# Gate rows of a hybrid decoder layer: transposing spread columns instead of transposing, copying and multiplying, and the last output tile finished in two halves

## The chip, the cores and the metric

One Trainium2 chip, all 8 cores, one launch. Each core does one prompt sequence (2048 tokens) and 16 sample sequences (8 tokens each, 128 rows together). The metric is the device time of the slowest core, in microseconds.

## What is computed

One decoder layer, for every token row x with 1024 features (the reference, cut to what matters):

```
mod = silu(c) @ w_ada + b_ada                 # per sequence: sh1, sc1, g1, sh2, sc2, g2
h  = rmsnorm(x, norm_pre_mix) * (1 + sc1) + sh1
zq, zf, zi, zg, zu, zv = split(h @ w_in)
m  = concat(hgrn2(zq, zf, zi, zg, state), gmlp(zu, zv)) @ w_out
x  = x + g1 * rmsnorm(m, norm_post_mix)
h2 = rmsnorm(x, norm_pre_ffn) * (1 + sc2) + sh2
f  = (silu(h2 @ w_gate) * (h2 @ w_up)) @ w_down
y  = x + g2 * rmsnorm(f, norm_post_ffn)
```

`mod` differs by sequence, not by token. All tokens of the core's prompt share one set (sequence 0 of 17 on the core); the 128 sample rows have 16 sets, each repeated for 8 rows.

## The kernel before

**Tiles and stages.** Tokens go in tiles of 128 rows: tiles 1 to 16 are the prompt, tile 0 the samples. A setup stage loads weights and makes the first part of `mod`. Then come rounds 8 to 24, in which the mixer runs (the list `PE_ORDER` from `pe_order()`, lines 107 to 165, writes TensorE's order out by hand; the other engines' programs walk the same rounds). The FFN starts inside rounds 21 to 24 with 16 units, and goes on in the list `REST`: 28 units of gate and up projections for tiles 1 to 8. A unit (`gate_up`, L596) is 16 matmuls of 128x512 into two PSUM banks; ACT takes silu of one (L880), DVE multiplies (L1240). After that `down` (L614) makes tiles 1 to 8, the units of the second half (tiles 9 to 16 and 0) follow, and `down` for these ends the kernel, with tile 0, the samples, last. Weights of units and of `down` are loaded by the POOL queue (L1525, L1601) some units ahead; the SP queue moves x and y.

**The modulation.** `Gs` (128 x 6 x 8 x 17) holds `mod` with features down the partitions: section, feature block c, sequence. Where it scales tiles whose tokens lie along the free axis it is used as it is. The gates g1 and g2 are needed the other way, as rows: `Gbc[:, 0, :]` holds the prompt's gate, the same 1024 numbers on all 128 partitions, and `Gbc[:, 1, :]` the samples' gates, one row per token. There are four such fills: n=0 (g1, prompt, in round 9), n=1 (g1, samples), n=2 (g2, prompt), n=3 (g2, samples). Each takes four steps that wait for one another:

- `gate_rows` on PE (key `gr`, L575 to L579): 8 transposes of `Gs[:, 4 + n // 2, c, :]` (128x17) into 17 rows of `pp[3]`, PSUM banks 6 and 7;
- `gate_rows` on ACT (L860): a copy of the 17 rows to SBUF (`mt`, or `xS` for n=3);
- `gate_rows_spread` on PE (key `gb`, L581 to L586): two float32 products with a selecting matrix, `selP` (row 0 to all partitions) or `selS` (row 1 + p // 8 to partition p), again into `pp[3]`;
- `gate_rows_spread` on ACT (L869): a copy of `pp[3]` to `Gbc`.

The dictionary `AFTER_UNIT` (L49) sets where they stand in `REST`: gr 1 after its unit 2, gb 1 and gr 2 after unit 3, gb 2 after unit 4, gr 3 after unit 9, gb 3 after unit 10. `pp[3]` is one buffer, so gr 2 waits until ACT has copied gb 1 away. It is also the buffer of `project_out` (key `wo`).

The FFN's scale and shift for the prompt, as rows in `xa[:, 3]` and `xa[:, 2]`, are made by `spread` (key `bc`, L588 to L594) in rounds 19 and 20: 8 float32 products of a column of `Gs`, read 128 times by a step of 0, with the identity; ACT copies them (L884).

**The end of a tile.** `out_square` on ACT (L838 to L843, through `square`, L724) sums the squares of the tile's 1024 columns into `ssm`; `out_rstd` on POOL makes rm from it in two instructions (L1398, L1400); `post_norm` on DVE (L1208) multiplies the PSUM tile by rm and `Gbc` into `mt`; `residual` on POOL (L1503) adds the x1 tile in `xr`; SP stores `xr` (L1780). `mt` and rm are single, so each step waits for the last tile's.

Of the kernel before, what the change touches and what calls it, by code (L numbers as in the profile page):

```python
# [6 lines left out]
F32 = mybir.dt.float32  # L7
# [41 lines left out]
AFTER_UNIT = {0: [("biasS",), ("sc", 0), ("spt", 0)], 1: [("o", 0)], 2: [("gr", 1)], 3: [("gb", 1), ("gr", 2)], 4: [("gb", 2)],  # L49
              6: [("wo", 0)], 9: [("gr", 3)], 10: [("gb", 3)], 11: [("tS", "S2", 0), ("tS", "S2", 1)]}  # L50
# [53 lines left out]
def pe_order():  # L104
# [8 lines left out]
    for R in ROUNDS:  # L113
# [6 lines left out]
        if R == 9:  # L120
            out.append(("gr", 0))
# [14 lines left out]
        if R == 9:  # L136
            out += [("gb", 0), ("q",) + gh]
# [38 lines left out]
def build_nc():  # L176
# [17 lines left out]
    with ExitStack() as es:  # L194
# [31 lines left out]
        selP = T("selP", [17, 128], F32); selS = T("selS", [17, 128], F32); Rep8 = T("Rep8", [8, 128], F32)  # L226
# [8 lines left out]
        ssm = T("ssm", [128, 1], F32); rm = T("rm", [128, 1], F32)  # L235
# [33 lines left out]
        grow = [mt, mt, mt, xS]  # L269
# [32 lines left out]
        e_con = Ev("pool_const", ["ones", "ident", "Mc", "identb", "selP0", "selP", "selS", "Rep8", "onesb", "nhalf", "PK1", "S0", "vst"])  # L302
# [10 lines left out]
        e_gr = Ev("pe_grow", range(4)); e_grc = Ev("act_grow", range(4)); e_gb = Ev("pe_gbc", range(4)); e_gbc = Ev("act_gbc", range(4))  # L313
# [14 lines left out]
        s_y = [Ev("st_y%d" % k, [i for i in YO if xbuf["y", i] == k], 16) for k in range(2)]  # L328
# [45 lines left out]
        for u in UNITS:  # L374
# [11 lines left out]
                  "gr": lambda n: e_grc.by(n), "gb": lambda n: e_gbc.by(n), "bc": lambda n: e_bcc.by(n),  # L386
# [4 lines left out]
        for key in PE_ORDER:  # L391
# [23 lines left out]
            if nm in ("wo", "gr", "gb", "bc"):  # L415
# [25 lines left out]
        def pe_program(e):  # L441
# [176 lines left out]
            def down(i):  # L618
# [5 lines left out]
                for half in range(2):  # L624
                    for j in range(NJ):
                        if half == 0 and i in (1, 9):
                            e.wait_ge(*l_wd[j // 2].all())
# [4 lines left out]
            for key in PE_ORDER:
# [65 lines left out]
                elif nm == "gb":  # L698
                    gate_rows_spread(key[1])
                else:  # L700
                    {"sc": scores, "spt": spatial, "ds": state_step, "o": outputs,
                     "bc": spread, "wo": project_out, "gr": gate_rows, "dn": down}[nm](key[1])

        def act_program(e):
# [133 lines left out]
            def out_square(kind, i):  # L838
# [4 lines left out]
                square((e_msq, (kind, i)), pr[:, :], D, 1 / 32, ssm[:])  # L843
# [9 lines left out]
            def gate_rows(n):  # L853
                e.wait_ge(*e_gr.by(n))
# [7 lines left out]
            def gate_rows_spread(n):  # L862
                e.wait_ge(*e_gb.by(n))
# [48 lines left out]
            for R in ROUNDS:  # L912
# [5 lines left out]
                if R == 9:  # L918
                    gate_rows(0)
# [16 lines left out]
                if R == 9:  # L936
                    gate_rows_spread(0)
# [31 lines left out]
            for n, u in enumerate(REST):  # L969
# [28 lines left out]
            for i in DOWN[1]:  # L998
                out_square("d", i)

        def dve_program(e):
# [185 lines left out]
            def post_norm(kind, i):  # L1187
                e.wait_ge(*e_rm.by((kind, i)))
                smp = 1 if i == 0 else 0
                if kind == "m":  # L1190
# [174 lines left out]
            for i in DOWN[1]:  # L1365
                post_norm("d", i)

        def pool_program(e):
# [123 lines left out]
            def out_rstd(kind, i):  # L1492
# [3 lines left out]
                rstd(rm[:], ssm[:], 1, e_rm.at((kind, i)))  # L1496

            def residual(kind, i):
# [134 lines left out]
            for i in DOWN[1]:  # L1633
                out_rstd("d", i)
                residual("d", i)

        def sp_program(e):
# [129 lines left out]
            for n, i in enumerate(YO):  # L1767
# [12 lines left out]
                e.dma_start(out=ys if i == 0 else yp_t[i - 1], in_=xr[:, xbuf["y", i], :]).then_inc(*s_y[xbuf["y", i]].at(i))  # L1780
# [83 lines left out]
```

## Time and profile before

| what | us |
|---|---|
| median of 3 runs | 958.18 (942.89 to 1054.59) |
| the profiled execution, its own time | 938.99 |
| its span on the slowest core, core 3 | 937.5 |
| spans of the 8 cores | 918.8 to 937.5 |
| busy PE, DVE, ACT, POOL on core 3 | 827.1, 421.0, 298.3, 363.9 |

The profiled execution lasts 938.99 us, 1.5 us more than the span from the first to the last instruction of core 3. A time inside the span counts from its first instruction. In the timeline a row is: start, duration, engine, line, operation, output<-inputs, shapes, count, and in brackets the idle time ahead of it with what ended it. In the chain of waits a row is: start, duration, and the work that the end of the kernel was waiting for then.

### The profile page before, as it was taken

What the parts mean: (1) busy time and instruction counts of PE and PEld (TensorE: products, weight loads), DVE (VectorE), ACT (ScalarE), POOL (GpSimd) and SP (SyncE); (2) the same over time, 40 slices, a digit from 0 to 9 for tenths busy, and PEclk for the clock granted to TensorE, in tenths of its full rate; (3) what the DMA queues carried; (4) which work ended last, traced back from release to release, by engine and by line L of the source; (5) the groups of instructions that cost most, each with busy time, mean ns of one, the idle gap of its engine ahead of it and who ended that gap; (6) DMA issues with size and microseconds to landing.
All of it is one profiled execution on the core that took longest, in us unless ns stands there. A gap on an engine that the chain in (4) does not pass through costs nothing.

```text
span 937.5 us, 15273 instructions; the slowest of 8 cores (918.8 to 937.5 us)
## 1 busy us (share of the span) xinstructions
PE 827.1 (88%) x4836; PEld 417.8 (45%) x4836; DVE 421.0 (45%) x630; ACT 298.3 (32%) x614; POOL 363.9 (39%) x456
## 2 busy tenths in 40 slices
PE   0496859896899897778999999999999999999994
PEld 0442524453454465334444444444455555554442
DVE  1175457984989976876531412133322222221111
ACT  2252444563457455433222311122111111110100
POOL 3122445764668776734230631234411111002332
PEclk9798879998999998999999999999999999999998
DMA  8999683698445338699887697646554444301322
GB/s 180 172 171 191 109 207 63 133 188 166 100 108 168 86 80 201 161 251 230 210 156 129 110 163 121 136 147 190 165 88 69 68 70 68 61 1 55 125 90 90
DMA packets 80655, 123.69 MB, mean 132 GB/s; under 512 B 44337, under 2 KB 44465, under 8 KB 79938
## 3 DMA queue, kind: packets, MB, share of 16 engines
q0 software_dynamic: 20528, 49.82, 33.7%
q1 hardware_dynamic: 60050, 72.89, 27.1%
q8 instruction: 42, 0.69, 0.3%
q14 instruction: 35, 0.29, 0.1%
HBM read 139.86 MB, written 22.81 MB: 174 GB/s over the span
## 4 chain that ended last, share of the span: by engine, by line
PE 60%; DMA 18%; DVE 10%; issue 5%; POOL 3%; ACT 2%; SPq 1%; POOLq 0%; DVEq 0%; ACTq 0%
PE pp L461 38%; PE pp L629 17%; DMA xa<-xp 5%; DMA wI<-w_in 4%; DMA ktok<-kf 3%; PE pp L492 2%; DVE Pi L1100 2%; DMA x1d<-xr 2%; DVE xa L1030 1%; DMA Gbc<-s 1%; DMA o_vp<-Pi 1%; DMA o_ss<-Gbc 1%; DVE Pb L1078 1%; DVE Sst L1146 1%; DMA tg<-s 1%
## 5 line engine op out<-in xcount | busy, mean ns | idle before, releaser
L461 PE MATMUL pp<-hT,qk 128*128 128x512 bf16 x880 | 201.8, 384 | 3.0 <-DVE Gbc L1231 1.2
L461 PEld LDWEIGHTS pp<-hT,qk 128*128 128x128 bf16 x880 | 85.8, 99 | 104.1 <-issue 10.9
L461 PE MATMUL pp<-wI,hT 128*128 128x512 bf16 x512 | 117.1, 383 | 4.7 <-DVE qk L1117 3.3
L724 ACT ACTIVATE junk<-pp 128x128 bf16<-128x128 f32 (+1 forms) x102 | 53.6, 525 | 206.7 <-PE pp L629 135.6
L1208 DVE SCALAR_TENSOR_TENSOR mt<-pp,rm,Gbc 128x1024 f32<-128x1024 f32 x34 | 42.5, 1251 | 123.6 <-POOL rm L1400 123.6
L1503 POOL TENSOR_TENSOR xr<-mt,xr 128x1024 f32<-128x1024 f32 x34 | 82.7, 2431 | 34.9 <-DVE mt L1208 32.6
L1240 DVE TENSOR_TENSOR wI<-Pi,pp 128x512 bf16<-128x512 f32 x45 | 30.9, 687 | 124.7 <-ACT Pi L880 124.7
L1240 DVE TENSOR_TENSOR wI<-Pb,pp 128x512 bf16<-128x512 f32 x43 | 29.6, 687 | 114.4 <-ACT Pb L880 114.4
L461 PEld LDWEIGHTS pp<-wI,hT 128*128 128x128 bf16 x512 | 50.2, 99 | 66.9 <-issue 10.0
L461 PE MATMUL pp<-wO,oabT 128*128 128x512 bf16 x272 | 65.6, 397 | 8.2 <-DMA oabT<-oab 6.4
L1525 POOL DMA_DIRECT2D qk<-w_gate x33 | 18.6, 564 | 136.2 <-PE pp L461 136.2
L880 ACT ACTIVATE Pi<-pp 128x512 f32<-128x512 f32 (+1 forms) x55 | 29.6, 539 | 130.2 <-PE pp L461 130.1
L1398 POOL TENSOR_SCALAR rm<-ssm 128x1 f32<-128x1 f32 x34 | 9.3, 274 | 152.0 <-ACT junk L724 151.1
L629 PE MATMUL pp<-vx,wI 128*128 128x512 bf16 x288 | 67.4, 379 | 0.0
L880 ACT ACTIVATE Pb<-pp 128x512 f32<-128x512 f32 (+1 forms) x55 | 29.0, 527 | 118.3 <-PE pp L461 118.3
L492 PE MATMUL pp<-hT,wI 128*128 128x512 bf16 x256 | 63.3, 397 | 1.0 <-DVE vx L1164 1.0
L629 PE MATMUL pp<-wO,wI 128*128 128x512 bf16 x256 | 60.5, 379 | 0.0
L1100 DVE RECIPROCAL Pi<-Pb 128x512 f32<-128x512 f32 x17 | 56.8, 3344 | 4.8 <-DMA o_vp<-Pi 4.8
L651 PE MATMUL pp<-ident,xa 128*128 128x128 f32 x160 | 28.1, 331 | 32.5 <-DVE xa L1030 24.9
L461 PEld LDWEIGHTS pp<-wO,oabT 128*128 128x128 bf16 x272 | 26.8, 101 | 40.9 <-issue 14.4
L629 PEld LDWEIGHTS pp<-vx,wI 128*128 128x128 bf16 x288 | 28.2, 98 | 34.0
L724 ACT ACTIVATE junk<-xa 128x1024 bf16<-128x1024 f32 x32 | 33.7, 1054 | 27.6 <-DMA xa<-xp 25.3
(256 smaller groups left out, 1264.1 us busy)
## 6 DMA issues: line engine op xcount, KB each, us to landing
x1d<-xr SPq DMA_DIRECT2D x17, 512.0 KB, 3.9
xr<-x1d SPq DMA_DIRECT2D x17, 512.0 KB, 3.7
qk<-w_gate POOLq DMA_DIRECT2D x33, 256.0 KB, 5.4
xa<-xp SPq DMA_DIRECT2D x16, 512.0 KB, 19.2
xr<-xp SPq DMA_DIRECT2D x16, 512.0 KB, 4.7
xa<-x1d SPq DMA_DIRECT2D x16, 512.0 KB, 5.0
yp<-xr SPq DMA_DIRECT2D x16, 512.0 KB, 2.6
qk<-w_up POOLq DMA_DIRECT2D x22, 256.0 KB, 6.6
```

Source lines behind the costliest of these rows:

```text
L461: i_ = e.matmul(out, lhsT=lhs(kc), rhs=rhs(kc), start=(kc == 0), stop=(kc == 7))
L492: i_ = e.matmul(out, lhsT=head_w(kind, h, kc), rhs=hT[:, buf_of(g), kc, :], start=(kc == 0), stop=(kc == 7))
L629: i_ = e.matmul(pr[:, half * 512:(half + 1) * 512], lhsT=act_at(j, part, c0, 128), rhs=wd_at[j][:, half * 512:(half + 1) * 512], start=(j ...
L651: i_ = e.transpose(out=out[:, t * 128:(t + 1) * 128], in_=xa[:, t, c * 128:(c + 1) * 128], identity=ident[:])
L724: e.activation(out=junk[:, 0:n], in_=src, func=AF.Square, scale=scale, accum_out=acc).then_inc(*out_ev[0].at(out_ev[1]))
L880: e.activation(out=tf[n % 2][:, 0:w], in_=bank(fills["gu", u][0][0])[:, 0:w], func=AF.Silu).then_inc(*e_si.at(u))
L1030: e.tensor_scalar(out=xa[:, t, :], in0=xa[:, t, :], scalar1=rp[:, k, t:t + 1], scalar2=None, op0=ALU.mult).then_inc(*e_xs.at((p, t)))
L1100: e.reciprocal(out=Pi[:], in_=Pb[:]).then_inc(*e_Pi.at((g, h)))
L1208: e.scalar_tensor_tensor(out=mt[:], in0=pr[:, :], scalar=rm[:, 0:1], in1=Gbc[:, smp, :], op0=ALU.mult, op1=ALU.mult).then_inc(*e_mt.at((ki ...
L1240: e.tensor_tensor(out=act_at(u[1], u[2], 0, n), in0=tf[k % 2][:, 0:n], in1=bank(fills["gu", u][0][1])[:, 0:n], op=ALU.mult).then_inc(*e_ac ...
L1503: e.tensor_tensor(out=xr[:, b, :], in0=mt[:], in1=xr[:, b, :], op=ALU.add).then_inc(*(e_x1 if kind == "m" else e_y).at(i))
L1525: e.dma_start(out=ring[k % NRING], in_=(w_gate if w == "gate" else w_up)[j]).then_inc(*l_blk[k % NRING].at((sg_, j, w)))
```

## The change

The four gate fills lose the 17-row detour. For the prompt (n=0, 2) PE transposes column 0 of `Gs`, read 128 times by a step of 0, straight into `pp[3]`: every one of 128 rows is then the gate. For the samples (n=1, 3) ACT first writes a wide copy in SBUF, each of the 16 columns repeated 8 times (128x1024), into `mt` or `xS`, and PE transposes its 8 blocks. `Gbc` is copied from `pp[3]` as before. `spread` does its 8 products as transposes. `selP` and its two memsets go. In `REST` the fills stand after units 3, 4 and 10, in round 9 where gb 0 stood.

The last tile (tile 0 of `down`) is finished in halves of 512 columns: the first half's squares are taken when its 22 matmuls are done, the second's at the end; POOL adds the two sums and makes rm; DVE scales both halves, one after the other; POOL adds the residual of the first half and DVE that of the second; SP stores two halves.

```diff
-AFTER_UNIT = {0: [("biasS",), ("sc", 0), ("spt", 0)], 1: [("o", 0)], 2: [("gr", 1)], 3: [("gb", 1), ("gr", 2)], 4: [("gb", 2)],
-              6: [("wo", 0)], 9: [("gr", 3)], 10: [("gb", 3)], 11: [("tS", "S2", 0), ("tS", "S2", 1)]}
+AFTER_UNIT = {0: [("biasS",), ("sc", 0), ("spt", 0)], 1: [("o", 0)], 3: [("gs", 1)], 4: [("gs", 2)],
+              6: [("wo", 0)], 10: [("gs", 3)], 11: [("tS", "S2", 0), ("tS", "S2", 1)]}
...
-        if R == 9:
-            out.append(("gr", 0))
...
-            out += [("gb", 0), ("q",) + gh]
+            out += [("gs", 0), ("q",) + gh]
...
-        grow = [mt, mt, mt, xS]
+        gwide = {1: mt, 3: xS}
...
-            def gate_rows(n):
-                take("gr", n)
-                e.wait_ge(*md_done(2 if n < 2 else 5))
+            def gate_spread(n):
+                take("gs", n)
+                if n % 2 == 1:
+                    e.wait_ge(*e_gx.by(n))
+                else:
+                    e.wait_ge(*md_done(2 if n < 2 else 5))
                 for c in range(8):
-                    i_ = e.transpose(out=pp[3][0:17, c * 128:(c + 1) * 128], in_=Gs[:, 4 + n // 2, c, :], identity=ident[:])
-                i_.then_inc(*e_gr.at(n))
-
-            def gate_rows_spread(n):
-                take("gb", n)
-                e.wait_ge(*e_grc.by(n))
-                for half in range(2):
-                    i_ = e.matmul(pp[3][:, half * 512:(half + 1) * 512], lhsT=(selP if n % 2 == 0 else selS)[:], rhs=grow[n][0:17, half * 512:(half + 1) * 512], start=True, stop=True)
-                i_.then_inc(*e_gb.at(n))
+                    src = bc(Gs[:, 4 + n // 2, c, 0:1], [[0, 128]]) if n % 2 == 0 else gwide[n][:, c * 128:(c + 1) * 128]
+                    i_ = e.transpose(out=pp[3][:, c * 128:(c + 1) * 128], in_=src, identity=ident[:])
+                i_.then_inc(*e_gs.at(n))
...
-                    i_ = e.matmul(pp[3][:, c * 128:(c + 1) * 128], lhsT=bc(Gs[:, 2 + n, c, 0:1], [[0, 128]]), rhs=ident[:], start=True, stop=True)
+                    i_ = e.transpose(out=pp[3][:, c * 128:(c + 1) * 128], in_=bc(Gs[:, 2 + n, c, 0:1], [[0, 128]]), identity=ident[:])
...
+                    if half == 0 and i == YO[-1]:
+                        i_.then_inc(*e_dn.at("half"))
...
+            def last_squares(i):
+                pr = pp[fills["dn", i][0][0] // 2]
+                e.wait_ge(*e_rm.by(norm_before("d", i)))
+                e.wait_ge(*e_dn.by("half"))
+                square((e_msq, "half"), pr[:, 0:512], 512, 1 / 32, ssm[:, 0:1])
+                e.wait_ge(*e_dn.by(i))
+                square((e_msq, ("d", i)), pr[:, 512:1024], 512, 1 / 32, ssm[:, 1:2])
...
-            def gate_rows(n):
-                e.wait_ge(*e_gr.by(n))
+            def gate_wide(n):
+                e.wait_ge(*md_done(2 if n == 1 else 5))
                 if n == 3:
                     e.wait_ge(*e_on.by(0))
                     e.wait_ge(*e_ob.by(0))
                 else:
-                    e.wait_ge(*(e_suD.by("wr") if n == 0 else e_x1.by(16) if n == 1 else e_gb.by(1)))
-                e.activation(out=grow[n][0:17, :], in_=pp[3][0:17, :], func=AF.Copy).then_inc(*e_grc.at(n))
+                    e.wait_ge(*e_x1.by(16))
+                e.activation(out=gwide[n][:].rearrange("p (c j i) -> p c j i", c=8, i=8), in_=bc(Gs[:, 4 + n // 2, 0, 1:2], [[17, 8], [1, 16], [0, 8]]), func=AF.Copy).then_inc(*e_gx.at(n))
...
                 elif n == 2:
-                    gate_rows(1)
+                    gate_wide(1)
                 elif n == 3:
-                    gate_rows_spread(1)
-                    gate_rows(2)
+                    gate_spread(1)
                 elif n == 4:
-                    gate_rows_spread(2)
+                    gate_spread(2)
...
                 elif n == 9:
-                    gate_rows(3)
+                    gate_wide(3)
                     norm_squares("S2")
                 elif n == 10:
-                    gate_rows_spread(3)
+                    gate_spread(3)
...
+            def last_norm(i):
+                e.wait_ge(*e_rm.by(("d", i)))
+                e.wait_ge(*e_y.by(YO[-2]))
+                e.wait_ge(*e_gbc.by(3))
+                pr = pp[fills["dn", i][0][0] // 2]
+                b = xbuf["y", i]
+                for half, ev in ((0, "half"), (1, ("d", i))):
+                    cs = slice(half * 512, (half + 1) * 512)
+                    e.scalar_tensor_tensor(out=mt[:, cs], in0=pr[:, cs], scalar=rm[:, 0:1], in1=Gbc[:, 1, cs], op0=ALU.mult, op1=ALU.mult).then_inc(*e_mt.at(ev))
+                e.wait_ge(*l_xr[b].by(("y", i)))
+                e.wait_ge(*e_mt.by(("d", i)))
+                e.tensor_tensor(out=xr[:, b, 512:1024], in0=mt[:, 512:1024], in1=xr[:, b, 512:1024], op=ALU.add).then_inc(*e_y2.at(i))
...
-            e.memset(selP[:], 0.0).then_inc(*e_con.at("selP0"))
-            e.wait_ge(*e_con.by("selP0"))
-            e.memset(selP[0:1, :], 1.0).then_inc(*e_con.at("selP"))
...
+            def last_rstd(i):
+                e.wait_ge(*e_msq.by(("d", i)))
+                e.wait_ge(*e_mt.by(norm_before("d", i)))
+                k = e_pe.n
+                e.tensor_scalar(out=rm[:], in0=ssm[:, 0:1], scalar1=ssm[:, 1:2], scalar2=EPS, op0=ALU.add, op1=ALU.add).then_inc(*e_pe.at(k))
+                e.wait_ge(*e_pe.by(k))
+                e.tensor_tensor(out=rm[:], in0=rm[:], in1=nhalf[:, 0:1], op=ALU.pow).then_inc(*e_rm.at(("d", i)))
+
+            def last_residual(i):
+                b = xbuf["y", i]
+                e.wait_ge(*l_xr[b].by(("y", i)))
+                e.wait_ge(*e_mt.by("half"))
+                e.tensor_tensor(out=xr[:, b, 0:512], in0=mt[:, 0:512], in1=xr[:, b, 0:512], op=ALU.add).then_inc(*e_y.at(i))
...
-                e.dma_start(out=ys if i == 0 else yp_t[i - 1], in_=xr[:, xbuf["y", i], :]).then_inc(*s_y[xbuf["y", i]].at(i))
+                if i == YO[-1]:
+                    e.dma_start(out=ys[:, 0:512], in_=xr[:, xbuf["y", i], 0:512]).then_inc(*s_y[xbuf["y", i]].at("half"))
+                    e.wait_ge(*e_y2.by(i))
+                    e.dma_start(out=ys[:, 512:1024], in_=xr[:, xbuf["y", i], 512:1024]).then_inc(*s_y[xbuf["y", i]].at(i))
+                else:
+                    e.dma_start(out=yp_t[i - 1], in_=xr[:, xbuf["y", i], :]).then_inc(*s_y[xbuf["y", i]].at(i))
```

## Rows read from the trace of the kernel before

**Rows 1.** Spans and clocks of two cores, the slowest and the fastest.
```profile
core 3: 937.5 us, clock 0.960
core 4: 918.8 us, clock 0.972
```

**Rows 2.** Chain of waits through the gate fills of REST, and after them.
```profile
488.94 0.87 PE pp L578 x8
489.81 3.45 PE pp L461 x16
493.27 1.92 PE pp L585 x4
495.38 1.03 ACT Gbc L869
496.76 1.59 PE pp L578 x8
498.35 4.58 PE pp L461 x16
502.93 1.91 PE pp L585 x4
...
537.25 55.41 PE pp L461 x256
```

**Rows 3.** PE by stretches: length, busy time, granted clock, DMA share, GB/s.
```profile
498.00:499.00 1.00, 1.00 (x5) 0.50 1.17 213
```

**Rows 4.** Chain of waits in round 18: 8 transposes of 128x128 float32.
```profile
329.67 0.87 PE pp L643 x8
```

**Rows 5.** Timeline of PE and DVE in rounds 19 and 20.
```profile
348.80 1.95 PE L593 MATMUL pp<-ident,Gs 128*128 128x128 f32 x16
...
364.95 3.35 DVE L1100 RECIPROCAL Pi<-Pb 128x512 f32<-128x512 f32 x1 [4.84 <-DMA o_vp<-Pi]
...
369.77 3.75 PE L593 MATMUL pp<-ident,Gs 128*128 128x128 f32 x16 [5.69 <-DVE mt L1208]
```

**Rows 6.** Timeline around the samples' transposes in REST.
```profile
532.86 0.74 DVE L1021 TENSOR_SCALAR mt<-xr,rS 128x1024 f32<-128x1024 f32 x1
...
535.30 1.04 PE L643 MATMUL pp<-ident,mt 128*128 128x128 f32 x8
...
537.25 1.02 PE L461 MATMUL pp<-hT,qk 128*128 128x512 bf16 x4 [0.92 <-DVE wI L1240]
```

**Rows 7.** Timeline of round 9, around the gate fill n=0.
```profile
147.23 0.63 ACT L829 ACTIVATE Sbf<-Sst 128x512 bf16<-128x512 f32 x1 [1.14 <-DVE Sst L1146]
147.77 1.01 ACT L869 ACTIVATE Gbc<-pp 128x1024 f32<-128x1024 f32 x1
...
149.24 3.61 PE L461 MATMUL pp<-wO,oabT 128*128 128x512 bf16 x16 [1.82 <-ACT Gbc L869]
```

**Rows 8.** Timeline of POOL's start.
```profile
2.34 0.19 POOL L1375 MEMSET selP<- 17x128 f32 x1
```

**Rows 9.** Timeline of the last tile, from its last matmul to its store.
```profile
925.91 1.02 ACT L724 ACTIVATE junk<-pp 128x1024 bf16<-128x1024 f32 x1 [8.38 <-PE pp L629]
...
928.43 1.28 DVE L1208 SCALAR_TENSOR_TENSOR mt<-pp,rm,Gbc 128x1024 f32<-128x1024 f32 x1 [8.28 <-POOL rm L1400]
930.22 2.34 POOL L1503 TENSOR_TENSOR xr<-mt,xr 128x1024 f32<-128x1024 f32 x1 [2.03 <-DVE mt L1208]
932.64 0.34 SPq L1780 DMA_DIRECT2D ys<-xr  x1
```

**Rows 10.** Groups by line and shape: count, busy us, mean ns, idle before.
```profile
L724 ACT ACTIVATE junk<-pp 128x128 bf16<-128x128 f32 x68 | 18.7, 276 | 20.3 <-PE pp L541 10.5 <-PE pp L546 4.2 <-PE pp L543 0.8
...
L1164 DVE SCALAR_TENSOR_TENSOR vx<-tg,pp 128x512 bf16<-128x512 f32 x16 | 11.0, 687 | 5.4 <-ACT tg L823 5.4
```

**Rows 11.** DMA issues by line: count, size, us from issue to landing.
```profile
ys<-xr SPq DMA_DIRECT2D x1, 512.0 KB, 2.6
```

**Rows 12.** Chain of waits in the middle of the mixer rounds.
```profile
201.72 14.90 DMA x1d<-xr
```

More of the change, by code:

```diff
@@ L225, in build_nc @@
         colv = T("colv", [128, 128], F32)
-        selP = T("selP", [17, 128], F32); selS = T("selS", [17, 128], F32); Rep8 = T("Rep8", [8, 128], F32)
+        selS = T("selS", [17, 128], F32); Rep8 = T("Rep8", [8, 128], F32)
         Esel = T("Esel", [128, 17], F32)
@@ L234, in build_nc @@
         sso = T("sso", [128, 4], F32); ro = T("ro", [128, 4], F32)
-        ssm = T("ssm", [128, 1], F32); rm = T("rm", [128, 1], F32)
+        ssm = T("ssm", [128, 2], F32); rm = T("rm", [128, 1], F32)
         bns = T("bns", [128, 6], F32); bna = T("bna", [128, 2], F32); rl = T("rl", [128, 1], F32)
@@ L327, in build_nc @@
         s_x1 = [Ev("st_x1_%d" % k, [i for i in TO if xbuf["x", i] == k], 16) for k in range(2)]
-        s_y = [Ev("st_y%d" % k, [i for i in YO if xbuf["y", i] == k], 16) for k in range(2)]
+        s_y = [Ev("st_y%d" % k, [i for i in YO[:-1] if xbuf["y", i] == k] + (["half", YO[-1]] if xbuf["y", YO[-1]] == k else []), 16) for k in range(2)]
         x1_stored = lambda i: s_x1[xbuf["x", i]].by(i)
@@ L363, in build_nc @@
         e_sds = Ev("pe_sds", range(NSAMP)); e_sn1 = Ev("dve_sn1", range(NSAMP)); e_sn2 = Ev("dve_sn2", range(NSAMP)); e_oic = Ev("act_oi", [0])
-        e_wo = Ev("pe_out", TO); e_dn = Ev("pe_down", YO)
+        e_wo = Ev("pe_out", TO); e_dn = Ev("pe_down", YO[:-1] + ["half", YO[-1]])
         xseq_n = [("m", i) for i in TO] + [("d", i) for i in YO]
-        e_msq = Ev("act_msq", xseq_n)
+        e_msq = Ev("act_msq", xseq_n[:-1] + ["half", xseq_n[-1]])
         e_rm = Ev("pool_rm", xseq_n)
-        e_mt = Ev("dve_mt", xseq_n)
-        e_x1 = Ev("pool_x1", TO); e_y = Ev("pool_y", YO)
+        e_mt = Ev("dve_mt", xseq_n[:-1] + ["half", xseq_n[-1]])
+        e_x1 = Ev("pool_x1", TO); e_y = Ev("pool_y", YO); e_y2 = Ev("dve_y2", [YO[-1]])
         e_gu = Ev("pe_gu", UNITS); e_si = Ev("act_silu", UNITS); e_ac = Ev("dve_act", UNITS)
@@ L385, in build_nc @@
                   "ds": lambda i: e_st.by(i), "o": lambda i: e_on.by(i), "wo": lambda i: e_mt.by(("m", i)), "dn": lambda i: e_mt.by(("d", i)),
-                  "gr": lambda n: e_grc.by(n), "gb": lambda n: e_gbc.by(n), "bc": lambda n: e_bcc.by(n),
+                  "gs": lambda n: e_gbc.by(n), "bc": lambda n: e_bcc.by(n),
                   "adq": lambda sec, k: e_mq.by((sec, k, 0))}
@@ L414, in build_nc @@
                 continue
-            if nm in ("wo", "gr", "gb", "bc"):
+            if nm in ("wo", "gs", "bc"):
                 bs = [6, 7]
@@ L697, in pe_program @@
                     gate_up(key[1])
-                elif nm == "gb":
-                    gate_rows_spread(key[1])
                 else:
                     {"sc": scores, "spt": spatial, "ds": state_step, "o": outputs,
-                     "bc": spread, "wo": project_out, "gr": gate_rows, "dn": down}[nm](key[1])
+                     "bc": spread, "wo": project_out, "gs": gate_spread, "dn": down}[nm](key[1])
         def act_program(e):
@@ L858, in gate_rows, with gate_spread @@
                 else:
-                    e.wait_ge(*(e_suD.by("wr") if n == 0 else e_x1.by(16) if n == 1 else e_gb.by(1)))
-                e.activation(out=grow[n][0:17, :], in_=pp[3][0:17, :], func=AF.Copy).then_inc(*e_grc.at(n))
-            def gate_rows_spread(n):
-                e.wait_ge(*e_gb.by(n))
+                    e.wait_ge(*e_x1.by(16))
+                e.activation(out=gwide[n][:].rearrange("p (c j i) -> p c j i", c=8, i=8), in_=bc(Gs[:, 4 + n // 2, 0, 1:2], [[17, 8], [1, 16], [0, 8]]), func=AF.Copy).then_inc(*e_gx.at(n))
+            def gate_spread(n):
+                e.wait_ge(*e_gs.by(n))
                 if n == 1:
@@ L917, in act_program @@
                     forget(*gh)
-                if R == 9:
-                    gate_rows(0)
                 for j in seqs[0:1]:
@@ L936, in act_program @@
                 if R == 9:
-                    gate_rows_spread(0)
+                    gate_spread(0)
                 if x is not None and R < EARLY:
@@ L997, in act_program @@
                     silu(u)
-            for i in DOWN[1]:
+            for i in DOWN[1][:-1]:
                 out_square("d", i)
+            last_squares(YO[-1])
         def dve_program(e):
@@ L1198, in post_norm @@
                         e.wait_ge(*e_gbc.by(1))
-                        e.wait_ge(*e_gb.by(2))
+                        e.wait_ge(*e_gs.by(1))
                 elif i == 1:
@@ L1364, in dve_program @@
                     product(u)
-            for i in DOWN[1]:
+            for i in DOWN[1][:-1]:
                 post_norm("d", i)
+            last_norm(YO[-1])
         def pool_program(e):
@@ L1495, in out_rstd @@
                     e.wait_ge(*e_mt.by(norm_before(kind, i)))
-                rstd(rm[:], ssm[:], 1, e_rm.at((kind, i)))
+                rstd(rm[:], ssm[:, 0:1], 1, e_rm.at((kind, i)))
             def residual(kind, i):
@@ L1632, in pool_program @@
                 blocks_upto(2 * NJ + 2 * j + NRING)
-            for i in DOWN[1]:
+            for i in DOWN[1][:-1]:
                 out_rstd("d", i)
                 residual("d", i)
+            last_rstd(YO[-1])
+            last_residual(YO[-1])
         def sp_program(e):
```

6 lines of the change are left out of this document (3 added, 3 removed).

## The prediction

> **What bounds the kernel now.** I read the spans of the cores first [rows 1]: core 3 is the slowest and sets the time, 937.5 us, and the profiled execution adds 1.5 us to that (938.99). So every sum below is made on core 3. Then the page's busy table: PE 88% of the span, no other engine half. A share says nothing about where a microsecond is worth something, so I went on to the chain of waits, which has two parts. Up to about 480 us, the chain changes engine every microsecond or two, with long waits for DMAs in it [rows 12]: PE there often stands waiting, and work taken off PE is worth little. From the last units of the sample states on it is PE, piece after piece, to the end of the last matmul [rows 2]: 256 matmuls in 55.41 us after 537 us are 216 ns each, which is 512 columns at 2.4 GHz, with no gap. In this second part a microsecond of PE is a microsecond of the kernel. Three of the four gate fills stand in it, one stands in the first part. Behind the last matmul comes a tail in which one operation waits for the other [rows 9].
>
> **The gate fills in REST, part by part.** The chain shows gr 1 at 488.94, one unit of 16 matmuls (3.45 us), gb 1 (1.92), then a wait to 496.76, in which ACT copies `pp[3]` to `Gbc` (1.03 and its semaphores), gr 2 (1.59), the next unit (4.58), and gb 2 to 502.93 + 1.91 = 504.84 [rows 2]. From 488.94 to 504.84 are 15.90 us, of which two units at the pace of the first are 6.90. The detour costs 9.00 us. This holds more than the instructions (0.87 + 1.92 + 1.91 and another 0.87): PE has no other work while ACT copies (496.76 - 495.19 = 1.57 us), and behind that pause the granted clock is 0.50, its 1.2 GHz level [rows 3], so gr 2 and the unit take 1.59 + 4.58 instead of 0.87 + 3.45, 1.85 us more.
>
> After the change PE does 8 transposes behind unit 3 and 8 behind unit 4. The trace has 8 float32 transposes of 128x128 at 0.87 us [rows 4]; the columns read with a step of 0 are not in the trace as transposes, but as the stationary operand of `spread`, where 16 passes took 1.95 us, 0.122 each [rows 5]. So 8 cost 0.87 to 0.98 if a transpose is one pass, and 1.95 if the repeated read made it two passes like the product. I take 0.87, the same operation and shape: 2 x 0.87 = 1.74, a gain of 7.26 (7.04 at 0.98 each; 5.1 if both took two passes).
>
> Does a new wait replace the one that goes? Fill 2 must wait until ACT has copied fill 1 out of `pp[3]`, but unit 4 (3.45 us) now lies between them and the copy takes 1.0. Fill 1 waits for ACT's wide copy, which ACT starts behind silu of unit 2, 0.2 + 0.6 us after that unit; unit 3 gives it 3.45 us for a copy of about 1.0. What is queued behind the wide copy on ACT is silu of unit 3, which can't start before that unit's end either. If a copy were late, PE would wait its length, 1 us for each of the two.
>
> Fill 3: gr 3 and gb 3 stand behind units 9 and 10 in the same way as the first pair, 0.87 + 1.91 = 2.78, and no unit between is slowed. They become 0.87: gain 1.91. What is late next here is the samples' norm: DVE scales its rows up to 532.86 + 0.74 = 533.60, and PE transposes them at 535.30 [rows 6], a slack of 1.70 us; PE arrives 1.91 us earlier, so it may wait 0.2 us, or with semaphores 0.5. But behind these transposes PE waits 0.92 us anyway for DVE's product of unit 11, whose banks the next unit needs [rows 6]. That hides it, so I count 0; without that cover it is 0.5.
>
> Sum for REST: 7.26 + 1.91 = 9.17 us, on the path, since PE has no gap from there to the last matmul. The weights must then arrive 9 us sooner. Their loads are issued by POOL when units end, so they move along with PE; no matmul of the stretch after 505 us waits for a DMA. I count 0, with the whole 9.17 as the far end (second rival).
>
> **The gate fill in round 9 and `spread`: worth nothing.** In round 9 PE loses 8 transposes of 0.87 and two products of 1.92, and gets one fill of 0.87: 1.9 us less work. But `wo` of tile 1 starts at 149.24, behind ACT's copy to `Gbc`, and this started at 147.77 because ACT does the copy of the state (147.23) first, which waited for DVE [rows 7]. DVE's order is not touched. PE's wait of 1.82 us becomes 3.7, and `wo` starts at the same time. ACT also loses its 17-row copy of 1.01 us, ahead of work that waits for PE and DVE. Bounds: a gain of 0; a loss if the longer pause costs the clock: `wo`'s 3.61 us at half the clock, 3.6. `spread` 0 in round 19 (1.95 us to 0.98) runs beside a DVE and POOL chain that ends in the store of `vrows`, and DVE stands 4.84 us for that store at 364.95 [rows 5]. `spread` 1 in round 20 (3.75 us, as it runs after a pause of 5.69) could lose half, 1.9, but it waits for DVE's `mt` itself, and what follows on the chain is DVE and POOL. I count 0 for each; the ends are 0 and a gain of 1.0 and 1.9.
>
> The setup loses two memsets of 0.19 [rows 8] ahead of POOL's first loads. They start up to 0.5 us earlier and share the DMA with x, which was issued before them: 0, from -0.5 to +0.5.
>
> **The tail.** Now, from `mt`'s start at 928.43, the add ends at 930.22 + 2.34 = 932.56, 4.13 us later; the store lands 2.6 us after its issue [rows 9, 11].
> - The last squares shrink from 1024 columns to 512. By the row of 128 columns (0.276) and that of 1024 (1.02) a straight line gives 0.60 [rows 9, 10]: 0.42 gained. The first half's squares are done some 4 us before.
> - rm keeps its two instructions: 0.
> - DVE scales a half in 0.69 [rows 10], POOL starts the first half's add 0.5 later, as it does now, and takes half of 2.34, 1.17, or up to 2.34 if DVE's add beside it slows it. So 2.4 to 3.5 after `mt`'s start. DVE's two scalings and its add are 3 x 0.69 + 0.2 = 2.3, so the first store waits for POOL, and the second for nothing but SP. Gain at the first store's issue: 0.6 to 1.8.
> - The second store is issued 0.4 to 0.5 behind the first (0.34 for an issue) and moves half the bytes: it lands 1.9 to 2.6 after its issue against 2.6, so 0.25 gained to 0.5 lost.
>
> Sum 0.5 to 2.5; I take 1.6, near the middle, with POOL slowed a little.
>
> **The sum.** 9.17 + 1.6 = 10.8, so 938.99 - 10.8 = 928.2, I say 928. The profiled execution is below the median shown (958.18) and all three runs (942.89 the lowest), so against that run the same gain would read 932.
>
> **A rule against it.** In the rows, 8 transposes of gr 1 are followed by a unit at 3.45 us, full pace [rows 2]: they did not cost the clock. The Trainium skill ("TensorE: Matmul & The Clock Gate", Part 4: PE-mode transpose) says that transposes don't count as PE activity for the clock the way matmuls do. By that rule more transposes in place of products would hold PE at the low level; it is the third rival below.
>
> **The rivals.**
> 1. A slow core is unlucky once more: slower than before. On core 3 the chain waited 14.90 us for one x1 store in the mixer rounds [rows 12]; core 4 is done 18.7 us earlier with the same work [rows 1]. If the shorter fill in round 9 and the loads that begin sooner shift the transfers so that the slowest core meets two such waits on its chain: 928.2 + 14.9 = 943. It decides from 10.8 us on, and two more give 958. For it: the spread of the cores. Against it: `wo` in round 9 starts when it did, so the transfers behind it are paced as before. The mirror image, core 3 spared that wait, gives 913 to 917.
> 2. Something else ends last in REST: the weights or the samples' norm take up what PE gives. All 9.17 lost: 937.4. Against it: no wait of PE for a load there.
> 3. The clock falls behind each fill, as the rule has it. Its price is read from gr 2 and its unit: 1.85 us for each of three, 5.6 together: 934. Against it: gr 1, and the transposes of round 18, 8 in 0.87 [rows 4].
> 4. The change doesn't do what it says: repeated columns are transposed in two passes. Two fills read them so in all, only n=2 in REST: 1.1 lost, 929; with all three fills at 1.95, 931.5.
> 5. PE's shorter work in rounds 9, 19 and 20 is worth something: up to 1.0 + 1.9 more, 925, and with the whole of round 9, 923.
>
> **How the numbers follow.** Forecast 0.60, from 925 to 932 by its own bounds (REST 8.8 to 9.2, tail 0.5 to 2.5, clock in round 9 up to 3.6); rival 1 0.07 and its mirror 0.06; rival 2 0.07; rival 3 0.08; rival 4 0.05; rival 5 0.07. From 919 to 943 I hold all but the mirror and the far part of rival 1; the lowest run shown above the profiled execution (3.9 us) fits in, too. 2% of the time before, about what a measurement of this kernel can tell from no change, is 19 us: below 920 is only the mirror and a little of rival 5, 0.08; above 958 only rival 1 twice, 0.03.
>
> **What would show it.** In the profile after, behind gate fills 1 and 2: 8 transposes in 0.87 each, the unit between them at 3.45, no wait of PE for ACT's `Gbc` copy and a granted clock of 1.0; from unit 3's start to fill 2's end 8.6 us. Fill 3 at 0.87, and the pause behind the samples' transposes still under 1 us. In round 9 the same pause ended by ACT's copy, only longer. From the start of the last squares to the span's end some 10.0 us instead of 937.5 - 925.9 = 11.6. The forecast is wrong if PE waits anew in REST, if a fill takes near 2 us, or if the slowest core reaches REST at a time more than 5 us from core 3's.

## The result and the profile after

The changed kernel takes 939.43 us (median of 20 runs, 935.15 to 1027.53) where the kernel before took 945.94 (median of 20) in the same session: a ratio of 0.9941 [0.9918, 0.9965], some 5.6 us less. The ratio, and every mean span below, leaves out executions in the chip's slower state (2 of the 20 of the changed kernel), so it is not the quotient of the two medians. The forecast was 10.8 less, 928, with a range from 919 to 943. The profiled execution took 937.39 us.

Spans of two cores of the kernel after, against [rows 1]. The slowest core is another one than before.
```profile
core 0: 917.6 us, clock 0.965
...
core 2: 935.8 us, clock 0.953
```

So I don't compare two slowest cores, but the same stretches on all eight. Four marks cut a core's span: the first matmul of the samples' bias in `REST`, the first matmul of `down`, the last one, and the end.

| stretch, mean of 8 cores, us | before | after | change forecast |
|---|---|---|---|
| start of the span to start of `REST` | 469.5 (459.6 to 478.3) | 475.4 (463.5 to 485.3) | 0 |
| start of `REST` to first `down` | 114.5 (114.0 to 115.4) | 108.6 (106.7 to 111.2) | -9.2 |
| `down` of the first half to the last matmul | 332.8 | 332.8 | 0 |
| last matmul to the end | 12.1 | 10.1 | -1.6 |

The tail gave more than forecast on every core, `REST` gave less, and its eight cores, alike before, now differ by 4.5 us. The stretch ahead of `REST` is 5.9 us longer, which eats most of the gain in this pair of executions. 3.7 us of that stood there ahead of `wo` of tile 1 in round 9 (by a mark explained below, DVE's scaling of `wO`: 142.3 us in the mean before, 146.0 after). The run e6 below has the code of before up to `REST`, and its profile has 145.3 and 473.3 at these two places: 3.8 of the 5.9 us are no more than the same code differs from one execution to another. What the change itself does there, in round 9, follows below.

**REST.** The timeline of PE on core 2, from the first gate fill on (columns as in [rows 6]; the end of a group of matmuls overlaps the next start, so starts are compared):
```profile
497.40 1.04 PE L580 MATMUL pp<-ident,mt 128*128 128x128 f32 x8
498.27 1.89 PE L459 MATMUL pp<-hT,qk 128*128 128x512 bf16 x8
500.00 1.89 PE L459 MATMUL pp<-hT,vst 128*128 128x512 bf16 x8
501.72 1.04 PE L580 MATMUL pp<-ident,Gs 128*128 128x128 f32 x8
502.60 1.89 PE L459 MATMUL pp<-hT,qk 128*128 128x512 bf16 x8
...
512.42 5.30 PE L459 MATMUL pp<-wO,oabT 128*128 128x512 bf16 x16 [2.75 <-DMA oabT<-oab]
...
531.37 1.04 PE L580 MATMUL pp<-ident,xS 128*128 128x128 f32 x8
532.24 3.62 PE L459 MATMUL pp<-hT,qk 128*128 128x512 bf16 x16
536.16 1.06 PE L640 MATMUL pp<-ident,mt 128*128 128x128 f32 x8 [0.30 <-DVE mt L1022]
537.65 1.89 PE L459 MATMUL pp<-hT,qk 128*128 128x512 bf16 x8 [0.42 <-DVE wI L1254]
```
The fills do what was forecast: from start to start 0.87, 0.88 and 0.87 us, the unit between the first two takes 3.45 (498.27 to 501.72), and PE waits for no copy. Fill 2 reads its columns with a step of 0 and costs no more than the others. But `wo` 0, the output projection of the sample tile, behind unit 6, waits 2.75 us for `oabT`, a wait that wasn't there, and then takes 5.30 us instead of 3.61. The chain of waits of the same core:
```profile
490.65 3.47 PE pp L459 x16
...
495.56 1.13 DVE oab L1157 x4
...
496.86 15.42 DMA oabT<-oab
512.28 0.14 issue
512.42 19.11 PE pp L459 x80
```
`oabT` is the DMA that transposes the samples' mixer output. It was as slow before. The tile `oabT` in `REST` of the kernel before, core 3:
```profile
L461 PE MATMUL pp<-wO,oabT x16: 379/379/379, 511.7 to 514.9; 128*128 128x512 bf16 x16
L1690 SPq DMA_TRANSPOSE oabT<-oab x1: 1387/1387/1387, 491.7 to 491.7; - x1
...
DMA to landing us min/median/max: 15.5/15.5/15.5
```
It was issued at 491.7, landed at 507.2, and `wo` 0 began at 511.7: a slack of 4.5 us. In both kernels it is issued 2.75 us behind the end of unit 2 (488.94 by [rows 2], 490.65 + 3.47 = 494.12 after), by way of ACT, DVE and SP, and no fill stands ahead of it; `wo` 0 stands behind units 3 to 6 and two fills, and comes 7.26 us sooner by the forecast's own sum. 7.26 - 4.5 = 2.76 us of wait; the trace shows 2.75. That these two agree so closely is chance, as they are from two cores: the slack was 3.6 to 6.4 us on the eight cores before, and the wait is 1.8 to 3.6 us after. Behind it the clock is gone, by stretches on core 2 (length; busy time of PE, of its weight loads, of DVE, ACT and POOL; granted clock, DMA share, GB/s; the first one holds all of the wait but its last 0.4 us):
```profile
507.00:512.00 5.00, 2.67 (x13) 0.98 (x11) 1.38 (x2) 0.60 (x1) 0.00 (x0) 1.00 1.11 187
...
513.00:514.00 1.00, 1.00 (x4) 0.42 (x3) 0.00 (x0) 0.00 (x0) 0.00 (x0) 0.50 0.00 0
```
Four of eight cores lose it there (`wo` 0 takes 5.30 to 6.32 us), four keep 3.61.

**Round 9.** The timeline around `wo` of tile 1, core 2, against [rows 7]:
```profile
149.78 1.27 DVE L1303 TENSOR_SCALAR wO<-wO,gnh 128x4096 bf16<-128x4096 bf16 x1
...
152.23 0.63 ACT L824 ACTIVATE Sbf<-Sst 128x512 bf16<-128x512 f32 x1 [2.24 <-DVE Sst L1147]
152.77 1.01 ACT L872 ACTIVATE Gbc<-pp 128x1024 f32<-128x1024 f32 x1
154.24 5.29 PE L459 MATMUL pp<-wO,oabT 128*128 128x512 bf16 x16 [4.06 <-ACT Gbc L872]
```
DVE's scaling of `wO` is a mark that all engines share here: `wo` starts 4.46 us behind it, as on all eight cores before (core 3: scaling at 144.78, `wo` at 149.24). So `wo` starts when it did, and PE's wait has grown, from 1.82 (core 3) to 4.06, as forecast (3.7). Behind it the granted clock is 0.50, its 1.2 GHz level, and `wo` takes 4.92 to 6.56 us on the eight cores, 5.49 in the mean, instead of 3.61:
```profile
155.00:156.00 1.00, 1.00 (x4) 0.41 (x3) 1.00 (x5) 0.00 (x0) 0.00 (x0) 0.50 0.00 0
```

**The tail.** The timeline of core 2 from the last squares, against [rows 9]:
```profile
926.26 0.60 ACT L719 ACTIVATE junk<-pp 128x512 bf16<-128x512 f32 x1 [4.06 <-PE pp L624]
...
928.44 1.41 DVE L1219 SCALAR_TENSOR_TENSOR mt<-pp,rm,Gbc 128x512 f32<-128x512 f32 x2 [7.89 <-POOL rm L1523]
929.33 1.26 POOL L1529 TENSOR_TENSOR xr<-mt,xr 128x512 f32<-128x512 f32 x1 [1.14 <-DVE mt L1219]
929.95 1.19 DVE L1222 TENSOR_TENSOR xr<-mt,xr 128x512 f32<-128x512 f32 x1
930.67 0.34 SPq L1809 DMA_DIRECT2D ys<-xr  x1
931.21 0.33 SPq L1811 DMA_DIRECT2D ys<-xr  x1
```
From the start of the squares to the span's end (935.8) are 9.5 us, 11.6 before; 10.0 had been forecast. The squares take the 0.60 forecast; POOL's half add takes 1.26, hardly slowed by DVE's add beside it, which itself takes 1.19 where 0.69 had been assumed.

### The profile page after: what moved, and what is told of

Same layout as the page of the kernel before. It is cut to its first block, busy times and chain, and to the rows that moved or that the text cites. A ratio compares the mean times of both kernels' runs of the same rounds, so it can differ in the third digit from the quotient of the medians.

```text
span 935.8 us, 15198 instructions; the slowest of 8 cores (917.6 to 935.8 us)
## 1 busy us (share of the span) xinstructions
PE 821.4 (88%) x4804; PEld 414.1 (44%) x4804; DVE 420.2 (45%) x632; ACT 296.3 (32%) x614; POOL 364.5 (39%) x454
## 4 chain that ended last, share of the span: by engine, by line
PE 60%; DMA 19%; DVE 9%; issue 5%; POOL 3%; ACT 2%; SPq 1%; DVEq 0%; POOLq 0%; ACTq 0%
PE pp L459 39%; PE pp L624 17%; DMA xa<-xp 5%; DMA wI<-w_in 4%; DMA oabT<-oab 3%; PE pp L490 2%; DMA ktok<-kf 2%; DVE Pi L1101 2%; DMA x1d<-xr 2%; DVE xa L1031 1%; DMA Gbc<-s 1%; DVE Sst L1147 1%; DMA o_vp<-Pi 1%; ACT junk L719 1%; DMA o_ss<-Gbc 1%
## 5 line engine op out<-in xcount | busy, mean ns | idle before, releaser
L459 PE MATMUL pp<-hT,qk 128*128 128x512 bf16 x880 | 199.5, 382 | 2.6 <-DVE Gbc L1245 1.7
L719 ACT ACTIVATE junk<-pp 128x128 bf16<-128x128 f32 (+2 forms) x103 | 53.7, 522 | 220.5 <-PE pp L624 134.0
L1515 POOL TENSOR_TENSOR xr<-mt,xr 128x1024 f32<-128x1024 f32 x33 | 80.4, 2438 | 33.4 <-DVE mt L1209 28.6
L459 PE MATMUL pp<-wO,oabT 128*128 128x512 bf16 x272 | 70.2, 418 | 17.1 <-DMA oabT<-oab 13.1
L1254 DVE TENSOR_TENSOR wI<-Pb,pp 128x512 bf16<-128x512 f32 x43 | 29.5, 687 | 106.7 <-ACT Pb L883 106.7
```

The costliest lines, as they stand in the source:

```text
L459: i_ = e.matmul(out, lhsT=lhs(kc), rhs=rhs(kc), start=(kc == 0), stop=(kc == 7))
L719: e.activation(out=junk[:, 0:n], in_=src, func=AF.Square, scale=scale, accum_out=acc).then_inc(*out_ev[0].at(out_ev[1]))
L1254: e.tensor_tensor(out=act_at(u[1], u[2], 0, n), in0=tf[k % 2][:, 0:n], in1=bank(fills["gu", u][0][1])[:, 0:n], op=ALU.mult).then_inc(*e_ac ...
```

## Experiments

Each was measured against the kernel before on its own chip. "Mean span" is the span averaged over the eight cores and the runs, against that of the kernel before; it is steadier than the slowest core, which changes from run to run. No ratio below lies 2% from 1; the interval of e11 alone reaches that far.

**1. `wo` 0 later.** If the wait for `oabT` is the loss in `REST`, two units more ahead of `wo` 0 give it back.
```diff
-              6: [("wo", 0)], 10: [("gs", 3)], 11: [("tS", "S2", 0), ("tS", "S2", 1)]}
+              8: [("wo", 0)], 12: [("gs", 3)], 13: [("tS", "S2", 0), ("tS", "S2", 1)]}
```
(and the same step of 2 in the lists of ACT, DVE and POOL that follow `REST`)

> The changed kernel with the output projection of the sample tile (wo 0), and the steps that follow it, two FFN units later in REST. Theory A: the gates' 9.2 us in REST were half spent on a new wait: wo 0 is reached 9 us sooner and finds the DMA that transposes its input still under way (it lands 14 to 16 us after its issue), and the pause drops the clock behind it. Then with two units (6.9 us) put between, no wait and no low clock is left there: REST (first matmul of biasS to the first of down) 105 to 106 us on every core, against 106.8 to 111.2 in the changed kernel and 114 to 115.5 before, and the time 2 to 4 us below the changed kernel's, 0.985 to 0.990 of the kernel before. Rival B: what was missing comes from the DMA traffic of the mixer rounds, not from REST: then the time stays at 0.994 of before although REST is shorter.

Measured: 0.9857 [0.9837, 0.9878], mean span -12.4. `wo` 0 takes 3.62 on all cores with no wait, and `REST` 104.8 to 104.9. The wait, its clock and the spread between cores are gone together, while the transfer itself is no faster (16.2 to 18.7 us). The time came out as theory A had it.

**2. ACT copies `Gbc` ahead of the state in round 9.** This takes PE's pause away without a change in PE's work.
```diff
+                if R == 9:
+                    gate_spread(0)
                 if m is not None:
                     state_copy(m)
-                if R == 9:
-                    gate_spread(0)
```

> The changed kernel with ACT's copy to Gbc of fill 0 (round 9) ahead of its copy of the state instead of behind it. Theory A: the shorter fill made PE's pause ahead of wo 1 4.0 us instead of 1.2 to 2.0, and the granted clock falls behind it, so wo 1 takes 4.9 to 6.6 us instead of 3.61 and the first x1 add comes 1.5 to 3 us later after the copy. With the copy first the pause is 2 to 2.6 us, wo 1 takes 3.61 on every core and starts 1.5 to 2 us sooner; the time is 1 to 4 us below the changed kernel's if the mixer rounds pass it on, the same if a DMA there ends last anyway (theory B).

Measured: 0.9909 [0.9892, 0.9925], mean span -9.1. The pause is 0.5 to 1.2 us and `wo` keeps its pace (3.61 on two cores; 4.36 on six, the pace of a clock of 0.81, of which more at the end). `REST` is still 106.9 to 112.6.

**3. Both.**

> Both edits at once: wo 0 two units later and the Gbc copy first. Theory A: REST 105 to 106 us, wo 1 at 3.61, the tail 10.1: 0.980 to 0.988 of the kernel before. Theory B: 0.994 as the changed kernel, within its interval.

Measured: 0.9854 [0.9821, 0.9887], mean span -12.8; again as **e12** on another chip:

> The kernel of the third run (wo 0 two units later, Gbc copy first) on this chip, beside the eleventh: the same two costs taken away, one of them in another way, so the same time within the intervals, 0.980 to 0.987.

Measured: 0.9851 [0.9804, 0.9898], mean span -14.6. `REST` is 104.8 to 105.4 in both. `wo` 1 takes 3.61 on all cores of e12, and on two of e3, whose other six have the 4.36 of experiment 2.

**4. Fill 0 done four times.** The same output; the pause of round 9 is filled with transposes, which tells whether they hold the clock.
```diff
-                for c in range(8):
+                for c in [k for _ in range(4 if n == 0 else 1) for k in range(8)]:
```

> The changed kernel with the 8 transposes of fill 0 in round 9 done four times over (the same output): 24 more transposes, 2.6 us, so PE's pause ahead of wo 1 falls from 4.0 to 1.4 us. If the pause is what costs the clock and transposes keep it, wo 1 takes 3.61 us on every core. If transposes don't count for the clock, as the rule has it, PE looks idle for even longer and wo 1 stays at 4.9 to 6.6. The time within 3 us of the changed kernel's either way.

Measured: 0.9922 [0.9904, 0.9940], mean span -9.0. The timeline of core 0:
```profile
139.04 3.66 PE L580 MATMUL pp<-ident,Gs 128*128 128x128 f32 x32
...
142.53 1.89 PE L490 MATMUL pp<-hT,wI 128*128 128x512 bf16 x8
...
144.54 1.01 ACT L872 ACTIVATE Gbc<-pp 128x1024 f32<-128x1024 f32 x1
146.02 3.61 PE L459 MATMUL pp<-wO,oabT 128*128 128x512 bf16 x16 [1.59 <-ACT Gbc L872]
```
3.5 us of transposes are followed by 8 products at full pace and, after a pause of 1.59, by `wo` in 3.61; so it is on each of the four cores of this run with a full clock there. A stretch of transposes did not act like a wait of that length.

**5. The change again, and its parts alone.** e5 is the changed kernel on another chip; e6 the kernel before with the tail in halves only; e7 the kernel before with only fill 0 as transposes (no `gr` 0) and `spread` as transposes; e10 with `spread` alone.

> The changed kernel, word for word, on the chip of this call, as the measure for the other three. Theory A: REST 107 to 111 us, PE waiting 2 to 4 us at wo 0 on every core, the tail 10.1; mean span over the cores 8 to 9 us below that of the kernel before on the same chip, 0.990 to 0.994 of its time.

> The kernel before with the last tile's halves alone; the gates and spread as before. From the last matmul's start to the span's end 10.1 us instead of 12.1 to 12.2 on every core, REST 114 to 115.5 as before: 2.0 us, 0.998 of the kernel before, which its interval will hardly set apart from 1.

> The kernel before with gate fill 0 (round 9) and spread (rounds 19 and 20) by transposes of repeated columns; REST and the tail as before. The prediction's view: worth nothing, 1.000. Theory A: PE pauses 3.9 to 4.2 us ahead of wo 1 instead of 1.2 to 2.0, wo 1 takes 4.4 to 6.6 us instead of 3.61, and some of that reaches the end: mean span 0 to 2.5 us above that of the kernel before, 1.000 to 1.003. Rival: the shorter spread in round 20 gives back 0.7 us or more, and the sum is at or below 1.000.

> The kernel before with spread alone (rounds 19 and 20) done as transposes; round 9, REST and the tail as before. The prediction's view, worth nothing: 1.000, mean span within 1 us of that of the kernel before; ACT's first copy of a sample state may come 0.7 us sooner behind round 20. If rounds 19 and 20 carry the loss of the seventh run, 1.003 to 1.006.

Measured: e5 0.9931 [0.9894, 0.9968], mean span -4.4, half of what was expected, `wo` 0 waiting 1.7 to 4.4 us. e6 1.0020 [0.9983, 1.0056]: last matmul to end 10.1 on every core, mean span -0.9, and nothing to be seen on the slowest core. e7 1.0062 [1.0017, 1.0106], above 1, mean span +3.0, more than the 2.5 at most that was expected, `wo` 1 in 4.95 to 6.49 us after pauses of 4.0 to 4.3. e10 1.0017 [0.9986, 1.0048], mean span +0.1: the shorter products of rounds 19 and 20 are worth nothing that can be seen, which leaves round 9 for what e7 loses (e9 below takes it back there).

**6. The loads that stand beside `oabT`.** POOL issues a burst of weight loads around it (timeline of the kernel after, core 2; the chain above has `oabT`'s transfer from 496.86):
```profile
494.23 0.62 POOL L1627 DMA_DIRECT2D qk<-w_down  x1
494.85 0.54 POOL L1627 DMA_DIRECT2D vx<-w_down  x1
495.37 0.55 POOL L1551 DMA_DIRECT2D qk<-w_gate  x1
495.89 0.56 POOL L1551 DMA_DIRECT2D qk<-w_up  x1
496.41 1.09 POOL L1627 DMA_DIRECT2D vx<-w_down  x2
```
Three more follow up to 499.9. The five `w_down` loads among these nine are for `down`, which starts at 592.9, so e8 issues them 7 units later and leaves the rest as in the kernel after.
```diff
-WD_AT = {n: [3 + n] for n in range(19)}
+WD_AT = {n + 7: [3 + n] for n in range(19)}
```

> The changed kernel with POOL's loads of w_down in REST seven units later (the same loads, wo 0 where the change has it). Theory D: the transposing DMA for wo 0 takes 14 to 16 us because POOL issues nine weight loads in a burst around it and the DMA engines are saturated (share 1.1) until it lands; without the five w_down loads among them it lands in 4 to 9 us, PE doesn't wait at wo 0, wo 0 takes 3.61, REST 105 us, and the time falls as much as by moving wo 0: 0.984 to 0.988 of the kernel before. Rival: the gate and up loads alone, or the queue of SP itself, hold it: then it still lands after 13 us or more, PE waits as in the changed kernel, and the time stays. A loss elsewhere is possible where the late w_down loads meet the first down tile.

Measured: 0.9880 [0.9828, 0.9931], mean span -9.9. The tile `oabT` in `REST`, core 2:
```profile
L459 PE MATMUL pp<-wO,oabT x16: 379/379/379, 508.1 to 511.3; 128*128 128x512 bf16 x16
L1718 SPq DMA_TRANSPOSE oabT<-oab x1: 1240/1240/1240, 495.5 to 495.5; - x1
...
DMA to landing us min/median/max: 3.9/3.9/3.9
```
It lands in 3.9 to 6.1 us instead of 14.4 to 16.2, `wo` 0 doesn't wait, and `REST` is 104.8 to 104.9 on all cores, as in experiment 1 by another way. So the transfer was slow because of the loads beside it. How the two share the engines shows in the packets (queue, packets, MB, share of the 16 engines; q0 has POOL's loads, q1 SP's transfers). Kernel after, core 2, from 502 to 508 us:
```profile
q0 software_dynamic: 497, 0.90, 94.7%
q1 hardware_dynamic: 494, 0.13, 18.4%
```
The same core of e8, from 497 to 499.3 us:
```profile
q1 hardware_dynamic: 1070, 0.32, 71.0%
q0 software_dynamic: 93, 0.16, 49.9%
```
Beside the burst one packet of the transfer, 0.26 KB, goes for each packet of a load, 1.8 KB; with few loads left the transfer's packets go more than five times as fast. The DMA share doesn't tell the two apart: it was 1.08 to 1.15 in the first case and 1.16 in the 3.8 us of the second. The Trainium skill ("DMA: Bandwidth & Descriptors", Queues, rings and completion order) says that each DMA engine goes round the queues that have work, a packet at a time; the trace agrees, with 497 packets of one queue to 494 of the other.

**7. Copy first without the rest, and the best of both.** e9 is e7 with the swap of experiment 2; e11 is e8 with it.

> The kernel of the seventh run (the kernel before with fill 0 and spread by transposes) with ACT's copy to Gbc ahead of its copy of the state in round 9. If the 3 us (mean span) and 0.6% that the seventh run lost come from PE's pause in round 9, they are gone: PE pauses 1.2 us or less ahead of wo 1, wo 1 takes 3.61 (4.36 on a core whose clock stands at 0.81 there), and the time is 0.996 to 1.001 of the kernel before. If they come from rounds 19 and 20 or from chance, it stays near 1.006.

> The changed kernel with the w_down loads seven units later and the Gbc copy first: both new costs taken away, wo 0 left where it is. REST 104.8 us, wo 1 at 3.61, the tail 10.1. Theory A and D: mean span 12 to 14 us below that of the kernel before, 0.980 to 0.987 of its time, below the eighth run's 0.988. If round 9's pause is hidden further on, 0.988 as the eighth.

Measured: e9 1.0002 [0.9961, 1.0042], mean span -2.9, so the loss of e7 is gone; e11 0.9813 [0.9778, 0.9847], mean span -15.2, 928.13 us against 945.93, the lowest ratio of all runs here. The timeline of e9, core 3:
```profile
145.72 1.27 DVE L1291 TENSOR_SCALAR wO<-wO,gnh 128x4096 bf16<-128x4096 bf16 x1
145.93 1.02 ACT L873 ACTIVATE Gbc<-pp 128x1024 f32<-128x1024 f32 x1
147.50 3.61 PE L459 MATMUL pp<-wO,oabT 128*128 128x512 bf16 x16 [1.28 <-DVE wO L1291]
```
`wo` starts 1.78 us behind DVE's scaling instead of 4.46 and is bound by the scaling itself: 2.7 to 2.9 us sooner than in the kernel before, on all eight cores.

**The sum of the pieces.** `REST` is 113.9 us in five profiles without its fills changed (before, e6, e7, e9, e10), 109.3 in four with the change and the wait (after, e2, e4, e5), 104.8 in five without the wait. `wo` 1, against the kernel before: 1.9 us late with the pause, 2.7 early with the copy first. The tail: 2.07.

| kernel | REST | tail | round 9 | sum | mean span, measured |
|---|---|---|---|---|---|
| e5, the change | -4.6 | -2.07 | +1.9 | -4.8 | -4.4 |
| e6 | | -2.07 | | -2.1 | -0.9 |
| e7 | | | +1.9 | +1.9 | +3.0 |
| e9 | | | -2.7 | -2.7 | -2.9 |
| e8 | -9.1 | -2.07 | +1.9 | -9.3 | -9.9 |
| e1 | -9.1 | -2.07 | +1.9 | -9.3 | -12.4 |
| e2 | -4.6 | -2.07 | -2.7 | -9.4 | -9.1 |
| e4 | -4.6 | -2.07 | 0 | -6.7 | -9.0 |
| e3, e12, e11 | -9.1 | -2.07 | -2.7 | -13.9 | -12.8, -14.6, -15.2 |

Most agree within 1.3 us. e1 and e4 come out 2 to 3 us better than the sum; both ran on the same chip as e2 and e3, where the mean span of the kernel before lay between 927 and 936 in six runs. Set side by side on that chip, the swapped copy brings next to nothing: e3 is 0.4 us below e1, e2 level with e4, where the sum has 4.6 and 2.7. In these four profiles four or six cores run some 150 us of the rounds at the clock of 0.81, which no other profile has; whether this hides the gain there is not shown. What round 9 costs and gives rests on e7, e9 and e10, on two other chips.

## Why the prediction missed

**The step that failed is "does a new wait replace the one that goes" in `REST`.** It was asked of ACT's copies and of the samples' norm, and "no matmul of the stretch after 505 us waits for a DMA", written of the weights, was read as if a wait of 0 were a slack without end; a wait for `oabT` stands nowhere in the sum. What stands on PE behind the removed detour is `wo` 0, its input was issued ahead of the detour, and the slack of that transfer was 4.5 us, to be read from the trace of before. The group of DMA issues gave 3.3 us as the median of 17 such transfers; the one on the path took 15.5. The gain of 9.17 itself was right: with the wait taken out, by two different ways, `REST` is 9.1 us shorter. The wait and the clock behind it took 4.5 of that in the mean of four profiles (in the profile above `REST` lost 3.3: 5.9 of 9.17 were left). This is rival 2 in kind (something else ends last in `REST`, at 0.07), with neither the weights nor the norm as its cause and at half its price.

**Round 9 was mis-sized.** Its mechanism was written down (the same end, a pause twice as long, a clock that may go, 3.6 at the most) and then counted as 0. It measured 1.9 us at `wo` 1, and 3.0 in the mean span of e7. It was no matter of chance: every core of after, e5, e7 and e8 lost its clock there. The bounds given beside the forecast were added up wrongly, too: `REST` 8.8 to 9.2, tail 0.5 to 2.5 and up to 3.6 lost make 927 to 933, not 925 to 932.

**Right:** the fills at 0.87 with the unit between at 3.45; fill 2's repeated columns in one pass (rival 4 falls); a wait of 0.30 us for the samples' norm where 0.2 to 0.5 was forecast; nothing for `spread` (e10), nor for PE's shorter work in round 9 (e7), so rival 5 falls; the tail, with 2.07 us where 1.6 was forecast. What the two memsets of the setup are worth was not tried alone.

**The rule on transposes (rival 3).** In the kernel after the granted clock stayed 1.00 through fills 1 and 2 on all eight cores, and in e4 through 32 transposes in a row on the four cores that were at 1.00, so no loss came from them; the losses came behind pauses. The Trainium skill ("TensorE: Matmul & The Clock Gate", Part 4: PE-mode transpose) says that transposes don't count as PE activity the way matmuls do. By that rule these stretches would have acted like waits; here they did not, and the measurement decides. It decides this for 3.5 us of transposes and no more, and it doesn't show that transposes raise a low clock: e4's pause was also shorter than the kernel after's (1.59 against 4.06).

**Rival 1** (an unlucky slow core): the slowest core reached `REST` 5.2 us later than core 3 had (483.51 against 478.35), one of the signs named for a wrong forecast. But 5.0 us stood there already at DVE's mark in round 9 (149.78 against 144.78), ahead of the changed pause; `wo` 1 then cost 1.7 more (5.29 against 3.61). The 5.0 are not told apart from the spread between the cores of one kernel, some 18 us before and after. 10.8 - 4.5 - 1.9 + 0.47 (the tail) = 4.9 us is what the steps give when corrected, and the ratio says 5.6 [3.3, 7.8].

## What to carry to other kernels

When work is taken off the engine that bounds a stretch, list what that engine consumes behind it, and for each input read the slack of that one transfer, from its own landing to its use, not the median of its group: the gain beyond the smallest slack becomes a wait. Where the removed work stood ahead of a wait that stays, the engine only stands longer, and on PE the matmuls behind may pay for that with the clock: look there for an order on another engine (here one swapped copy) that ends the wait sooner. Loads that nobody needs yet are best kept away from a transfer that somebody waits for.

## What had not been expected of the hardware

- One SBUF to SBUF transposing DMA took 14.4 to 16.2 us beside a burst of weight loads and 3.9 to 6.1 with five of them moved away: its small packets went one for one with the large ones of the loads.
- The clock does not answer to every pause alike: at `wo` 0 of the kernel after, a wait of 2.75 us was followed by 5.30 us of matmuls on core 2, and one of 2.86 by 3.61 on core 7. In round 9 each of the eight waits of 4 us or so cost it. There the code of before is not always spared: in e6 waits of 2.05 and 2.07 us were followed by 5.30 and 5.27 us of matmuls on two cores, those of 1.68 to 1.96 by 3.61 on the other six.
- A third level of the granted clock, 0.81, was seen on one chip (e1 to e4), also with no pause ahead; 16 matmuls then take 4.36 us instead of 3.61. The stretch from 149 to 153 us of e4, core 2 (columns as in the stretches of `REST` above):
```profile
149.00:153.00 4.00, 4.00 (x17) 1.68 (x16) 3.38 (x7) 0.00 (x0) 0.00 (x0) 0.81 0.00 0
```
